# First modulation block computed in two halves by features, x loaded first, FFN pieces between the halves

## The edit

The weights of the first block are laid out anew, so that units 0 to 7 hold shift and scale of feature tiles 0 to 3 and units 8 to 15 those of tiles 4 to 7. x is loaded ahead of all units. TensorE does units 0 to 7 and the two statistics matmuls, then two of the first three products by pieces: unit 8 ahead of piece 0, units 9 and 10 ahead of piece 1, units 11 to 15 ahead of piece 2; the third product follows over all four pieces. VectorE makes mod_a and mod_b in two halves, with the second half of the normalized tokens between them. The high and low parts of the third weight tile move from ahead of piece 0 to behind piece 2. The four filler matmuls ahead of the FFN are removed.

```diff
--- before.py
+++ after.py
@@ -280,6 +280,7 @@
         ln_done = sem("ln_done")
         rstd_done = sem("rstd_done")
         mab_done = sem("mab_done")
+        mab_first = sem("mab_first")
         modg_done = sem("modg_done")
         u_done = sem("u_done")
         us_step = sem("us_step")
@@ -402,7 +403,7 @@
             return d is not None and d % DC == DC - 1
 
         def mods_ready(l, k, gate):
-            return -(-(l * NMOD + 24 * k + (24 if gate else 16)) // ADA_T)
+            return -(-(l * NMOD + 24 * k + (24 if gate else 16)) // ADA_T) + 1
 
         def pair(l, f, p, c):
             return (l * 2 + f) * NFF + PBASE[p] + c
@@ -464,9 +465,9 @@
             sp.dma_start(b_ada[:], bada).then_inc(const_in, 16)
             sp.dma_start(ln_g[:], lng).then_inc(const_in, 16)
             sp.dma_start(fin_g[:], fing).then_inc(const_in, 16)
+            sp.dma_start(x[:], xT).then_inc(x_in, 16)
             for u in range(8):
                 load_ada(u, u, 0)
-            sp.dma_start(x[:], xT).then_inc(x_in, 16)
             load_main(0)
             load_main(1)
             for dst, src in ((gains, gains_in), (tri, tri_in), (bd, bd_in),
@@ -663,17 +664,22 @@
                 def next_hi(k):
                     first_hi(k, seven(l, f, 0, PL), unit(l, f, 0, 2 * PL) + (k == 2), w0)
 
-                if gi == 0:
-                    split_hi(2, 2)
-                act.wait_ge(mab_done, 2 * g + 2)
+                if gi:
+                    act.wait_ge(mab_done, 2 * g + 2)
+                else:
+                    act.wait_ge(mab_first, 2)
                 at6 = l * OUT_T + 3 * DC + DC - 2 if f else (out_tile(l - 1, 1, 2, DC - 2) if l else None)
                 piece_hi(0)
                 if gi:
                     half_square(g, DC - 2, 1, at6)
                 piece_hi(1)
+                if gi == 0:
+                    act.wait_ge(mab_done, 2 * g + 2)
                 piece_hi(2)
                 if gi:
                     half_square(g, DC - 1, 1, at6)
+                else:
+                    split_hi(2, 2)
                 piece_hi(3)
                 if gi:
                     norm_rstd(g, 1)
@@ -1121,11 +1127,20 @@
                                    start=(j == 0), stop=(j == DC - 1))
                 mm.then_inc(aslot_free, 1)
 
+            def ada_first(u):
+
+                part, j = u // DC, u % DC
+                pe.wait_ge(ada_full[j], 16 * (part + 1))
+                for e in range(4):
+                    mm = pe.matmul(ADA_ACC[part][AG * e:AG * (e + 1), 0:256], c_st[:, j, :],
+                                   araw[j][:, e * 256:(e + 1) * 256], start=(j == 0), stop=(j == DC - 1))
+                mm.then_inc(aslot_free, 1)
+
             def ada_step(d):
 
                 t = d // DC
-                if d % DC == 0 and t >= 2:
-                    pe.wait_ge(ev_done, t - 1)
+                if d % DC == 0:
+                    pe.wait_ge(ev_done, max(2, t))
                 for k in range(2):
                     ada_unit(2 * d + k, d - DC + 2, k)
 
@@ -1175,13 +1190,12 @@
                             pe.wait_ge(c11_done, seven(l, f, p, c))
                         product(0, 4, B21, BY, True).then_inc(p2_mm, 1)
 
-                    def three_by_piece():
+                    def by_piece(units, between):
                         for q in range(4):
-                            if q == 2 and gi:
-                                stat(3 * l + 2 * f, 1)
+                            between(q)
                             pe.wait_ge(t_ready, 10 * gi + q + 1)
                             i, k0 = (B11, B21)[q // 2], 2 * (q % 2)
-                            for c, up in ((0, 0), (0, 1), (1, 0)):
+                            for c, up in units:
                                 n, slot = n0 + c, 2 * c + up
                                 b = BW if up else BZ[c]
                                 if q == 0:
@@ -1234,8 +1248,20 @@
                         if ada_pair(l, f, p, c) is not None:
                             ada_step(ada_pair(l, f, p, c))
 
+                    def first_mods(q):
+                        for u in ((8,), (9, 10), (11, 12, 13, 14, 15), ())[q]:
+                            ada_first(u)
+
+                    def last_stat(q):
+                        if q == 2:
+                            stat(3 * l + 2 * f, 1)
+
                     if p == 0:
-                        three_by_piece()
+                        if gi:
+                            by_piece(((0, 0), (0, 1), (1, 0)), last_stat)
+                        else:
+                            by_piece(((0, 0), (0, 1)), first_mods)
+                            by_piece(((1, 0),), lambda q: None)
                         straight(1, 0, 1)
                         ada_half(0)
                         for c in range(PL):
@@ -1714,13 +1740,10 @@
             pe.wait_ge(const_in, 64)
             pe.wait_ge(cst_done, 2)
 
-            for u in range(ADA_U):
-                if u == 12:
-                    for s in range(2):
-                        stat(0, s)
-                ada_unit(u, u // 8, u % 8)
-            for _ in range(4):
-                pe.matmul(bank[7][:, 0:HALF], ones[:], acc[:, cols[0]], start=True, stop=True)
+            for u in range(DC):
+                ada_first(u)
+            for s in range(2):
+                stat(0, s)
             pe.wait_ge(cst_in, 16 * 5)
             for l in range(DEPTH):
                 ffn(l, 0)
@@ -1736,17 +1759,35 @@
 
             def ada_evict(t):
                 dve.wait_ge(aslot_free, ADA_U * (t + 1))
-                if t:
-                    dve.wait_ge(mod_done, t)
+                dve.wait_ge(mod_done, t + 1)
                 dve.transpose(ev[:], ADA_ACC[t % 2][:, :]).then_inc(ev_done, 1)
 
             def ada_bias(t):
 
                 f16 = slice(ADA_T * t, ADA_T * (t + 1))
-                dve.wait_ge(ev_done, t + 1)
+                dve.wait_ge(ev_done, t + 2)
                 dve.tensor_tensor(mods[:, f16, :], ev[:].rearrange("p (b r) -> p b r", r=AG)[:, :, 0:NS],
                                   b_ada[:, f16].unsqueeze(2).broadcast_to((P, ADA_T, NS)), ALU.add)\
                     .then_inc(mod_done, 1)
+
+            def first_mod_ab(part):
+
+                n = slice(4 * part, 4 * part + 4)
+                dve.wait_ge(aslot_free, DC * (part + 1))
+                if part:
+                    dve.wait_ge(mod_done, 1)
+                dve.transpose(ev[:, 0:256], ADA_ACC[part][:, 0:256]).then_inc(ev_done, 1)
+                dve.wait_ge(ev_done, part + 1)
+                dve.tensor_tensor(mods[:, 0:ADA_T, :].rearrange("p (k m) r -> p k m r", k=2)[:, :, n, :],
+                                  ev[:, 0:256].rearrange("p (k m r) -> p k m r", k=2, r=AG)[:, :, :, 0:NS],
+                                  b_ada[:, 0:ADA_T].rearrange("p (k m) -> p k m", k=2)[:, :, n].unsqueeze(3)
+                                  .broadcast_to((P, 2, 4, NS)), ALU.add).then_inc(mod_done, 1)
+                dve.wait_ge(mod_done, part + 1)
+                done = mab_done if part else mab_first
+                dve.scalar_tensor_tensor(out=mod_a[:, n, :], in0=mods[:, DC + 4 * part:DC + 4 * part + 4, :], scalar=1.0,
+                                         in1=ln_g[:, 0, 0, n].unsqueeze(2).broadcast_to((P, 4, NS)),
+                                         op0=ALU.add, op1=ALU.mult).then_inc(done, 1)
+                dve.tensor_copy(mod_b[:, n, :], mods[:, n, :]).then_inc(done, 1)
 
             def mod_ab(l, k):
 
@@ -1811,11 +1852,9 @@
                 if g == 0:
                     for q in range(1, 4):
                         piece(q)
-                    ada_evict(0)
-                    ada_bias(0)
-                    mod_ab(0, 0)
-                    low_plain(2)
-                dve.wait_ge(mab_done, 2 * g + 2)
+                    first_mod_ab(0)
+                else:
+                    dve.wait_ge(mab_done, 2 * g + 2)
                 if g:
                     second_half(at6, DC - 2, w6)
                     piece(1)
@@ -1829,11 +1868,19 @@
                     piece(3)
                     for m in (DC - 2, DC - 1):
                         add_half(g, m, 1)
+                else:
+                    scaled(0)
+                    scaled(1)
+                    first_mod_ab(1)
+                    dve.wait_ge(mab_done, 2)
                 piece_lo(2)
+                if g == 0:
+                    low_plain(2)
                 dve.tensor_tensor(nsv, xsv, by_sequence(mod_a), ALU.mult).then_inc(sam_step, 1)
                 piece_lo(3)
-                scaled(0)
-                scaled(1)
+                if g:
+                    scaled(0)
+                    scaled(1)
                 low_plain(pl + 3)
                 dve.wait_ge(sam_step, 3 * gi + 1)
                 dve.wait_ge(rstd_done, 2 * g + 2)
@@ -2562,7 +2609,8 @@
                 main.append(tiles(w_out[PBASE[p] * P:(PBASE[p] + PORT[p]) * P]))
```

(3 more changed lines are left out.)

## The program it belongs to

```python
def ada_mod(c, w, b):                       # w: 1024 x 9216 per layer
    m = jax.nn.silu(c) @ w + b
    return jnp.split(m[:, None, :], N_MOD, axis=-1)
def modulate(x, g, shift, scale):
    return rmsnorm(x, g) * (1.0 + scale) + shift
def swiglu(x, w_in, w_out):
    a, b = jnp.split(x @ w_in, 2, axis=-1)
    return (jax.nn.silu(a) * b) @ w_out
...
        sh1, sc1, g1, sh2, sc2, g2, sh3, sc3, g3 = ada_mod(c, p['w_ada'][l], p['b_ada'][l])
        x = x + 0.5 * (1.0 + g1) * swiglu(modulate(x, p['ln_g'][l, 0], sh1, sc1),
                                          p['w_ffn1_in'][l], p['w_ffn1_out'][l])
```

## Baseline

| | |
|---|---|
| median of 3 runs | 2583.5 us (2582.14 to 2583.76) |
| span of the profiled execution | 2580.3 us |
| TensorE busy | 2503.5 us (97%) |
| VectorE busy | 1524.5 us (59%) |
| ScalarE busy | 1073.3 us (42%) |
| TensorE's waits for modulation units | 17.3 us in 6 waits, longest 9.7 us |
| 0 to 20 us | TensorE busy 9.39 us, granted clock 0.97, DMA share 0.88 |
| 80 to 90 us | TensorE busy 7.72 us, granted clock 1.00, DMA share 0.44 |

### Profiler output for the unedited kernel

How to read it: one execution, slowest core, us unless ns; L and a number is a source line. 1 busy time by engine, 2 the same in 40 slices (tenths; PEclk the granted TensorE clock), 3 DMA queues, 4 the chain that set the end, 5 groups by cost and what they waited for, 6 DMA issues and landing times. The chain is left out here.

```text
span 2580.3 us, 42175 instructions
## 1 busy us (share of the span) xinstructions
PE 2503.5 (97%) x17052; PEld 2344.5 (91%) x17052; DVE 1524.5 (59%) x2623; ACT 1073.3 (42%) x1823; POOL 384.9 (15%) x160
## 2 busy tenths in 40 slices
PE   6999999999999999999999999999999999999998
PEld 4899999999878899999998999999988798999997
DVE  5746637534854764745577365476357638557374
ACT  5433424432653542433454244244335535425243
POOL 0020020332111002020200201112312010200203
PEclk9999999999999999999999999999999999999999
DMA  6443424231421342433424244222216111312222
GB/s 258 147 148 115 164 82 164 95 99 58 154 77 42 107 156 90 160 127 107 148 98 164 98 147 139 90 99 94 84 42 190 41 50 66 99 65 84 82 80 92
DMA packets 83566, 283.84 MB, mean 110 GB/s; under 512 B 9936, under 2 KB 14960, under 8 KB 82864
## 3 DMA queue, kind: packets, MB, share of 16 engines
q1 hardware_dynamic: 76976, 263.80, 30.3%
q10 hardware_dynamic: 6400, 17.37, 2.3%
HBM read 274.68 MB, written 6.46 MB: 109 GB/s over the span
## 5 line engine op out<-in xcount | busy, mean ns | idle before, releaser
L1148 PE MATMUL bank<-t_hi,w_hi 128*128 128x320 f32 x2400 | 750.3, 313 | 16.2 <-DVE w_lo L2012 5.4
L1150 PE MATMUL bank<-t_hi,w_lo 128*128 128x320 f32 x2400 | 741.8, 309 | 0.0
L1149 PE MATMUL bank<-t_lo,w_hi 128*128 128x320 f32 x2400 | 741.1, 309 | 0.0
L523 POOL TENSOR_TENSOR w_lo<-raw,w_hi 128x1024 fp32r<-128x1024 f32 x156 | 384.7, 2471 | 2164.0 <-ACT w_hi L542 2164.0
L1148 PEld LDWEIGHTS bank<-t_hi,w_hi 128*128 128x128 f32 x2400 | 450.9, 188 | 73.1 <-issue 64.9
L1149 PEld LDWEIGHTS bank<-t_lo,w_hi 128*128 128x128 f32 x2400 | 450.7, 188 | 0.0
L1150 PEld LDWEIGHTS bank<-t_hi,w_lo 128*128 128x128 f32 x2400 | 450.5, 188 | 0.0
L1110 PE MATMUL bank<-h_hi,w_hi 128*128 128x320 f32 x1408 | 436.6, 310 | 0.9 <-DVE h_lo L2111 0.9
L1112 PE MATMUL bank<-h_hi,w_lo 128*128 128x320 f32 x1408 | 435.1, 309 | 0.0
L1111 PE MATMUL bank<-h_lo,w_hi 128*128 128x320 f32 x1408 | 435.0, 309 | 0.0
L542 ACT CAST w_hi<-raw 128x1024 fp32r<-128x1024 f32 x176 | 183.7, 1048 | 317.7 <-PE bank L1112 266.7
(11 more groups left out here) (282 smaller groups left out, 3994.4 us busy)
## 6 DMA issues: line engine op xcount, KB each, us to landing
raw<-in_wmain SPq DMA_DIRECT2D x336, 512.0 KB, 3.6
araw<-in_wada SPq DMA_DIRECT2D x144, 512.0 KB, 4.5
x<-in_xT SPq DMA_DIRECT2D x1, 2560.0 KB, 14.9
pk_t<-in_pastkT SPq DMA_DIRECT2D x10, 256.0 KB, 3.7
pv<-in_pastv SPq DMA_DIRECT2D x10, 256.0 KB, 4.4
s_s<-in_s ACTq DMA_DIRECT2D x4, 512.0 KB, 5.2
glas<-s_s ACTq DMA_DIRECT2D x4, 512.0 KB, 3.3
uk_t<-in_ukT ACTq DMA_DIRECT2D x2, 1024.0 KB, 7.1
```

What stands on the lines that cost most here:

```text
L523: pool.tensor_tensor(w_lo[slot][:], raw[slot % 2][:].rearrange("p (c m) -> p c m", m=P), w_hi[slot][:].bitcast(F32), ALU.subtract).then_in ...
L1148: pe.matmul(out, hi, t_hi[i][:, c, :], start=first and c == 0, stop=False, skip_group_check=True)
L1149: pe.matmul(out, hi, t_lo[i][:, c, :], start=False, stop=False, skip_group_check=True)
L1150: mm = pe.matmul(out, lo, t_hi[i][:, c, :], start=False, stop=(c == 3), skip_group_check=True)
```

## A guess before measuring

The prediction took DMA to bound the start before, and the second weight tile's arrival to hold the chain after. Products 4.9 us late, less 2.3 us of idle time, gave +2.6 us: 2586 us, range 2582 to 2590.

## Measured

New time over old: 1.0017, so close to no change.

The changed kernel takes 2587.22 us in the median of 18 runs (2582.84 to 2592.67), the kernel before 2583.39 us (2580.78 to 2585.3) beside it. The ratio is 1.0017, with a 95% interval from 1.0011 to 1.0023: 3.8 us slower, clear of noise, and inside the 0.2% that was called no change. The profiled execution has a span of 2585.5 us (2580.3 before) and took 2587.29 us.

A forecast was written before the change was run, and what follows sets the result against it.

The forecast's parts named there:

- the 0.2% that was called no change: Whole kernel: a time within 0.2% of before, given a chance of 0.83, against 0.04 faster and 0.13 slower.
- The end of the modulation is set by DMA before the change.: Start, kernel before: DMA engines full until about 36 us, the last modulation unit ending at 36.3 us.
- The first FFN matmul comes 6.9 us earlier, at 33.9 us.: Start, TensorE: the first normalized piece arrives at 33.9 us, 6.9 us earlier than before.
- Piece 0 runs at half clock and costs 1.5 us more.: Behind TensorE's idle time ahead of 33.9 us: 12 matmuls at half clock cost some 3.3 instead of 1.8 us.
- The first three products end 4.9 us late, at 56.3 us.: First 72 FFN matmuls on TensorE: they end at about 56.3 us instead of 51.4 us, 4.9 us late.
- the way to a slower verdict: Second wait: the clock drops again and idle time at 80 us is not given back, about 2590 us; slower 0.13.
- Idle time near 80 us absorbs 2.3 us.: Between 80 and 90 us: the 1.4 us weight wait and other idle time, 2.3 us together, absorb part of the delay.
- its own 2.8 us: VectorE: its own chain was taken to be late by about 2.8 us.
- The total, +2.6 us.: Whole kernel: +2.6 us, 0.1%, giving 2586 us, range 2582 to 2590.

## Looking back

### Why the prediction was nearly right

The main cause of the 3.8 us is TensorE's clock: the change opens two waits of 6.4 and 4.1 us on TensorE, the granted clock falls from 1.00 to 0.50 in each, and the matmuls behind them run at half speed until 5.7 and 5.5 us after the restart. With filler matmuls (their result is not read) in both waits, and nothing else changed, the clock stayed at 1.00 over the start and the kernel took 2583.1 us instead of 2587.2 us, ratio 1.0001 (0.9992 to 1.0010) to the kernel before. The earlier start buys nothing even then: the first FFN matmul was at 33.9 instead of 40.8 us, yet the first three products ended at 53.8 against 51.4 us, because the last modulation unit, now behind FFN work, ended at 41.2 instead of 36.3 us.

- *The end of the modulation is set by DMA before the change.* Right as far as tested. With x loaded ahead of the units in the kernel before, and nothing else changed, the last unit ended at 36.7 us against 36.3 us, and the ratio was 1.0005 (0.9996 to 1.0014).
- *The first FFN matmul comes 6.9 us earlier, at 33.9 us.* Right: 33.7 us. It is bought with modulation units that TensorE does behind FFN work, so the last unit ends at 43.5 us (predicted 43.3) and the second half's pieces start at 47.6 us (predicted 47.6).
- *Piece 0 runs at half clock and costs 1.5 us more.* Right in kind and size: its 12 matmuls, the first quarter of two products, took about 3.4 us, against 1.9 us with both waits filled. The half clock lasted on through the two units behind it (1.94 against 1.07 us).
- *The first three products end 4.9 us late, at 56.3 us.* Mis-sized: 5.8 us late, at 57.2 us. The sum left out the second fall of the clock, which was named only as the way to a slower verdict. With fillers in the second wait alone, so that only the first fall is left as in the sum, the products ended at 56.1 us. By the traces the 5.8 us are made of 3.4 us of clock (57.2 to 53.8 us with fillers), 1.4 us of the third weight tile's high and low parts standing ahead of the last piece (53.8 to 52.4 us when they are made before the second half of the modulation as well), and 1.0 us left (52.4 against 51.4 us).
- *Idle time near 80 us absorbs 2.3 us.* This step failed. Both waits are still there, 1.2 and 0.8 us instead of 1.4 and 0.9 us, and the matmul behind the first starts at 88.6 instead of 83.0 us: 5.6 of 5.8 us had not been absorbed. The traces of the six experiments say the same: the products end 1.0 to 4.7 us late there, and the matmul behind that wait starts 0.6 to 4.3 us late, so at most 0.4 us is absorbed. The prediction took VectorE's chain to be late by its own 2.8 us. It was at first, but at 77.5 us VectorE waits 3.8 us for TensorE, and from there on it is as late as TensorE. The row of VectorE after, and the one of before for the same product, from the two timelines:

```profile
77.48 0.49 DVE L1907 TENSOR_TENSOR g<-g,bank 128x320 f32<-128x320 f32 x1 [3.79 <-PE bank L1165]
```

```profile
71.66 0.49 DVE L1860 TENSOR_TENSOR g<-g,bank 128x320 f32<-128x320 f32 x1 [0.76 <-PE bank L1150]
```

The weight loads that the wait near 80 us hangs on are issued when VectorE's later steps have read the buffers, at 82.53 instead of 76.72 us. Here the wait follows TensorE's own progress around a loop through VectorE and the DMA queue, and it moves with a delay instead of swallowing it.

- *The total, +2.6 us.* Measured +3.8 us in the medians and +5.2 us in the two profiled spans. With the second fall put in and the absorption taken out, the sum would have been 5.6 us (4.9 + 0.9 - 0.2); that 2.6 came within 1.2 us of the median is in part luck. The start's delay isn't given back soon: the same VectorE instruction, before and after, is still 5.6 us late near 300 us.

```profile
300.05 1.23 DVE L2012 TENSOR_TENSOR w_lo<-raw,w_hi 128x1024 fp32r<-128x1024 f32 x1
```

```profile
305.67 1.22 DVE L2059 TENSOR_TENSOR w_lo<-raw,w_hi 128x1024 fp32r<-128x1024 f32 x1
```

Later the distance depends on the execution. It is 7.0 us near 1745 us and 3.9 us near 1900 us, and between them the kernel before has two stretches at half clock (granted 0.84 from 1770 to 1780 us and 0.83 from 1840 to 1850 us) where the changed kernel has 1.00. Such stretches stand at other places in other traces (near 1940 us after, near 570, 670 and 2140 us with the fillers), and the changed kernel waits 1.0 us on a late weight load near 2355 us where the kernel before doesn't. From 5.2 us to the 3.8 us of the medians most is explained: a span is about 1.9 us shorter than the time of its execution wherever both are on record, so the profiled execution of the kernel before took about 2582.2 us, 1.2 us under its median, and that of the changed kernel is at its median. The run-to-run spread, 2582.8 to 2592.7 us, is wider than before the change (2580.8 to 2585.3 us).

How the loss divides between the two waits stays open. With fillers in the first wait alone the kernel took 2582.1 us, in the second alone 2583.9 us, both level with the kernel before (ratios 0.9998 and 1.0003), although their traces had the products end 3.9 and 4.7 us later than before. That work kept in the waits gives the loss back is shown, and that filling one of them was enough; that each microsecond at the start of one trace counts one to one in the median is not, and these two runs speak against it.

The Trainium skill (TensorE: Matmul & The Clock Gate, HAM oscillation — how this bites in real kernels) describes this loss: a wait lets the clock fall, and the work behind it starts cold. By that section the trace agrees, with matmuls 0.267 us apart behind each wait and 0.147 us later.

### What to carry to other kernels

Work that is pulled ahead of a long wait on TensorE opens a gap behind it; compare the start that is won (7 us here) with the new gaps (10.5 us here) and with what the work behind them loses at half speed (3.4 us here), and keep a filler in a gap where nothing useful fits. Before idle time further on is counted as absorbing a delay, follow what the wait hangs on: where that is a loop through the delayed engine itself, the wait moves along and nothing is absorbed. Split the work only if the last input's own chain doesn't move: here the last unit's end went from 36.3 to 43.5 us although TensorE waited for the data of none of the last seven units. And two profiled executions can be further apart than the medians, here by 5.2 against 3.8 us.

### What the runs showed of the hardware that was not expected

- The clock fell at the end of a gap of 2.15 us on TensorE in one execution of the kernel before with x loaded first, while a gap of 2.15 us left it at 1.00 in the profiled execution of the kernel before itself. So the length of the gap alone didn't settle it. The Trainium skill (TensorE: Matmul & The Clock Gate, What's actually happening) says of the warm-up that the point where the clock changes varies from run to run; these traces show it of the fall, which came 1.4 us ahead of the matmul that ends the second wait in the changed kernel (46.2 and 47.6 us) and 1.0 us behind it when the third weight tile was made early (48.1 and 47.1 us).
- The recovery took longer than from the kernel before: work restarted at 33.71 us and the clock was back at about 39.4 us, 5.7 us later; before, work restarted at 26.26 us and it was back by about 29.2 us, 2.9 us later.
- The granted clock in the windows can't be trusted ahead of its first recorded change. After, it reads 1.00 from 0 to 28 us, but the matmuls of the modulation units tell another speed. Their rows of the changed kernel in three stretches (smallest, median and largest duration in ns, and first and last start in us):

```profile
L1135 PE MATMUL bank<-araw,c_st x8: 634/635/636, 22.0 to 22.4; 128*32 128x256 f32 x8
```

```profile
L1135 PE MATMUL bank<-araw,c_st x8: 376/379/403, 26.7 to 26.9; 128*32 128x256 f32 x8
```

```profile
L1135 PE MATMUL bank<-araw,c_st x16: 634/634/636, 37.2 to 38.5; 128*32 128x256 f32 x16
```

At 22 us they take what they take at 37 us, where the granted clock is 0.50: TensorE ran at half clock there too. The units lost nothing by it, since each of them waits about 0.2 us for its DMA, but it says that the start is read from durations. The same column reads 1.00 from 28 to 38 us in the run with the third weight tile made early, while the first 12 FFN matmuls there start 0.27 us apart, as at half clock. The Trainium skill (TensorE: Matmul & The Clock Gate, What's actually happening) has the throttled state as the default, and these durations agree.
